# Conv accumulators of VectorE in SBUF instead of PSUM, one add moved from GpSimd to VectorE, and a new split of the 31 taps

## The chip, the cores and the metric

One core of one Trainium2 chip runs the kernel. The metric is device time in microseconds (us). Engines are called PE (TensorE; PEld are its weight loads), DVE (VectorE), ACT (ScalarE), POOL (GpSimd) and SP (SyncE, which issues the DMAs). Every tile has 128 partitions.

## The reference, cut to what matters

Two layers on 512 tokens of width 1024. Layer 0 mixes with a neighbourhood attention and an HGRN2 scan, layer 1 with a conformer convolution; both end with a SwiGLU block. The change touches the convolution alone:

```
u = h @ w1 + b1                                   # 1024 -> 2048
u = u[..., :D_MODEL] * sigmoid(u[..., D_MODEL:])
u = depthwise_conv(u, w_dw, width=31) + b_dw      # 31 taps, one filter per feature
u = silu(layer_norm(u, ln_g, ln_b))
y = u @ w2 + b2
```

## The kernel before

Activations lie transposed: 1024 features are 8 groups of 128 partitions, the 512 tokens run along the free axis. A GEMM in float32 accuracy is made of three fp32r matmuls per 128x128 weight block: high part of the weights by high and low part of the activations, low part of the weights by the high part. Each weight piece (128x1024) comes by DMA into `raw`, ACT copies it into the rounded `whi` (`split_hi`, L280), and POOL computes `wlo = raw - whi` (`split_lo`, L287), which reads two SBUF tiles. `whi` and `wlo` are double buffers; a piece can be split when the GEMM of the piece two before it is done. A GEMM of one piece is 24 matmuls (L326 to L328).

The convolution stage goes over the 8 feature groups k, with semaphores between engine programs whose order is written out by hand:

- PE: the two GEMM pieces of group k+1, then `conv_taps(k)`: TM taps as fp32 matmuls with diagonal weights into bank 4 (L975). `conv_taps(k)` waits for r_done(k-1), that is, until bank 4 has been read for group k-1.
- ACT: two `split_hi` for the next group's pieces, the sigmoid of group k (L1258), TM diagonals (L1266), then TP products of U with one tap weight each (L1273), then the square of the joined row of group k-1 (L1174).
- POOL: two `split_lo` for the next group's pieces, TP-1 adds that sum the products into `pool_sum` (L604, L607), the sum of squares of group k-1 (L569), and at the end `RC[k] = RC[k] + pool_sum` (L613), which waits for DVE's `join_chains(k)`. That one stands in DVE's program behind U of group k+1. So POOL's `split_lo` for the next pieces stand behind that wait.
- DVE: U of group k (L1745: one input in PSUM), `join_chains(k-1)` (L1721), `join_sum(k-2)` (L1734), then TA+TB taps in two alternating chains (L1761 and L1763 the first of each, L1767 the others). The chains are held in PSUM banks 5 and 6, the running sum over groups in bank 7. After the ninth tap comes `join_taps(k-1)` (L1727), which adds bank 4 and releases r_done.

A tap on DVE is `dst = U * weight + dst`: in0 is U in SBUF, in1 is the chain, before the change in PSUM. After group 7 PE computes the layer norm's statistics (L916 to L922) and the rest of the layer follows. After the taps the values are in RC (8 groups, SBUF).

Group 7 is outside the loop and has its own split of the taps, TA7, TB7, TM7, TP7, with more taps on PE.

Of the kernel before, what the change touches and what calls it, by code (L numbers as in the profile page):

```python
# [41 lines left out]
T = 512  # L42
# [12 lines left out]
PAD = TAPS // 2  # L55


TA, TB, TM, TP = 9, 9, 6, 7

TA7, TB7, TM7, TP7 = 6, 6, 12, 7  # L60
assert TA + TB + TM + TP == TAPS and TA7 + TB7 + TM7 + TP7 == TAPS
ALPHA = (2 * 2) ** 0.25
LN_EPS, RMS_EPS = 1e-5, 1e-6
# [24 lines left out]
def build(nc, xT, ctxT, cvec, vecs, ident_d, lvl_d, bias_d, mask_d, w_sc1, wmod, w_in, w_out, w_up, w_dn, cv1, cv2,  # L88
          out):
    fp32, f32r, u8 = mybir.dt.float32, mybir.dt.float32r, mybir.dt.uint8  # L90
    ACT, ALU, AX = mybir.ActivationFunctionType, mybir.AluOpType, mybir.AxisListType

    stack = ExitStack()
    with stack:
# [4 lines left out]
        REST = H0 + 49152  # L99
        TMP = REST + 94336  # L100

        def at(name, shape, offset, dt=fp32):
            return nc.alloc_sbuf_tensor_at(name, [P] + shape, dt, offset=offset)
# [94 lines left out]
        A_lo = at("A_lo", [FC, T], REST + 16384 + 45056, f32r)  # L198
        U = at("U", [2, T + 2 * PAD], REST + 16384)
        RC = at("RC", [8, T], REST + 16384 + 8192)  # L200
        pool_sum = at("pool_sum", [2, T], REST + 45056)
        prod = at("prod", [TP7, T], REST + 49152)
        diag = at("diag", [2, TM, P], REST + 67584)
# [2 lines left out]
        acc = at("acc", [2, T], REST + 114688)  # L206
# [4 lines left out]
        bank = [stack.enter_context(nc.psum_tensor(f"bank{i}", [P, 512], fp32)) for i in range(8)]  # L211


        def sem(name):
# [30 lines left out]
             "r_done", "sq_done", "rs_done", "qs_done", "acc_zero", "st_mean", "st_sq", "ln_vec", "ln_mu", "ln_m2",  # L245
             "ln_var", "ln_v", "ln_l", "ln_rstd", "ln_d", "ln_t", "ln_h", "ln_hi", "ln_lo", "ln_ax", "ln_x")]
        ln_d_pool, ln_t0, ln_h0 = sem("ln_d_pool"), sem("ln_t0"), sem("ln_h0")
        (up_s, up_a, up_hi, up_lo, cv_s, cv_u, cv_pad, cv_a, cv_b, cv_diag, cv_mm, cv_prod, cv_sum, cv_join, cv_rc) = [
            sem(n) for n in ("up_s", "up_a", "up_hi", "up_lo", "cv_s", "cv_u", "cv_pad", "cv_a", "cv_b", "cv_diag",
                             "cv_mm", "cv_prod", "cv_sum", "cv_join", "cv_rc")]  # L250

        HALF = (slice(0, T // 2), slice(T // 2, T))

# [3 lines left out]
        def taps_of(k):  # L257

            return (TA7, TB7, TM7, TP7) if isinstance(k, int) and k == 7 else (TA, TB, TM, TP)
# [235 lines left out]
        def _(pool):  # L495
# [11 lines left out]
            for s in range(NSLOT):  # L507
                if s % 2 == 0 and s // 2 < len(UNITS):
                    w = s // 2
                    t, h = UNITS[w]  # L510
                    _, nl = window(t)
# [3 lines left out]
                    dst = comb[:, w % 2, 0:ROWS * nl * TILE_W].rearrange("p (r c) -> p r c", r=ROWS)  # L515
                    nc.gpsimd.tensor_tensor(dst, bias[:, h, :, off:off + nl * TILE_W], KIND_MASK[t][:],
                                            ALU.add).then_inc(n_comb, 1)
                k = s - 2
                if 0 <= k < NITEM:
                    u, e, d, head, i = hg(k)  # L520
                    pool.wait_ge(g_exp, k + 1)
                    if e == 0:
                        b = EX[:, k % 4]
# [12 lines left out]
                    else:  # L536
                        nb, H = halves(e)
                        b = EX[:, k % 4].rearrange("p c t -> p (c t)").rearrange("p (b two h) -> p b two h", two=2, h=H)
# [5 lines left out]
                k = s - 6  # L544
                if 0 <= k < NITEM and k % 16 == 0:
                    u, e, d, head, i = hg(k)
# [4 lines left out]
                k = s - 8  # L551
# [41 lines left out]
            def cv1_body(it):  # L593
                for b in range(2):
                    k = 2 * it + b
                    if not (isinstance(k, int) and k == 0):
                        split_lo(pool, it + N_CV1 // 4, 2 * b + 2)
                        split_lo(pool, it + N_CV1 // 4, 2 * b + 3)
                    for a in range(taps_of(k)[3] - 1):
                        pool.wait_ge(cv_prod, TP * k + a + 2)  # L600
                        if a == 0:
                            if not (isinstance(k, int) and k < 2):
                                pool.wait_ge(cv_rc, k - 1)
                            ins = nc.gpsimd.tensor_tensor(pool_sum[:, b], prod[:, 0], prod[:, 1], ALU.add)  # L604
                        else:
                            pool.wait_ge(cv_sum, (TP - 1) * k + a)
                            ins = nc.gpsimd.tensor_tensor(pool_sum[:, b], pool_sum[:, b], prod[:, a + 1], ALU.add)  # L607
                        ins.then_inc(cv_sum, 1)
                    if not (isinstance(k, int) and k == 0):
                        sum_sq(2, k + 15)  # L610
                    pool.wait_ge(cv_sum, (TP - 1) * k + taps_of(k)[3] - 1)
                    pool.wait_ge(cv_join, k + 1)
                    nc.gpsimd.tensor_tensor(RC[:, k], RC[:, k], pool_sum[:, b], ALU.add).then_inc(cv_rc, 1)  # L613

            cv1_body(0)
            with pool.Fori(1, 3) as it:
# [679 lines left out]
        def _(dve):  # L1296
            V = nc.vector
# [42 lines left out]
            for kc in range(KC):  # L1340
                dve.wait_ge(sh_in[kc], 16)
                for c in range(2):
                    a_, b_ = sh_acc[:, c], sh_w[:, kc]
                    if kc == 0:
                        ins = V.tensor_scalar(a_, b_, cact[:, 0, c:c + 1], None, ALU.mult)
                    else:
                        dve.wait_ge(sh_done, 2 * kc + c - 1)
                        ins = V.scalar_tensor_tensor(out=a_, in0=b_, scalar=cact[:, kc, c:c + 1], in1=a_,
                                                     op0=ALU.mult, op1=ALU.add)
                    ins.then_inc(sh_done, 1)  # L1350
            dve.wait_ge(sh_mm, 1)
            for j in range(KC + 1):
                if j < KC:
                    dve.wait_ge(mod_done, j + 1)
                    b = vec[:, VEC["b_mod"] + j:VEC["b_mod"] + j + 9:8].unsqueeze(2).broadcast_to([P, 2, 2])
# [23 lines left out]
            for n in range(32):  # L1379
                kind, f = divmod(n, 4)  # L1380
                i, v = n - 4, -1
# [64 lines left out]
            for s in range(NSLOT):  # L1446
# [5 lines left out]
                k = s - 4  # L1452
# [55 lines left out]
                k = s - 6  # L1508
# [75 lines left out]
            def add_up(count, k, src):  # L1584
                dve.wait_ge(r_done, count + 1)
                dve.wait_ge(rs_done, count - k)
                dve.wait_ge(acc_zero, k + 1)
                V.tensor_tensor(acc[:, 0], acc[:, 0], src, ALU.add).then_inc(rs_done, 1)
# [122 lines left out]
            ln(1, XA)  # L1711
            mod_values(1, 40, 48, 10)

            B_CA, B_CB, B_SUM = bank[5], bank[6], bank[7]

            def join_chains(k):

                ta, tb_, _, _ = taps_of(k)
                dve.wait_ge(cv_a, TA * k + ta)
                dve.wait_ge(cv_b, TB * k + tb_)  # L1720
                V.tensor_tensor(RC[:, k], B_CA[:], RC[:, k], ALU.add).then_inc(cv_join, 1)  # L1721

            def join_taps(k):

                dve.wait_ge(cv_rc, k + 1)
                dve.wait_ge(cv_mm, k + 1)
                V.tensor_tensor(RC[:, k], RC[:, k], bank[4][:], ALU.add).then_inc(r_done, 1)  # L1727

            def join_sum(k):

                dve.wait_ge(r_done, k + 17)
                dve.wait_ge(rs_done, k + 14)
                last = isinstance(k, int) and k == 6
                V.tensor_tensor(acc[:, 0] if last else B_SUM[:], B_SUM[:], RC[:, k], ALU.add).then_inc(rs_done, 1)  # L1734

            def conv_body(it):
                for b in range(2):
                    k = 2 * it + b
                    dve.wait_ge(cv_pad, 1)
                    dve.wait_ge(cv_s, k + 1)  # L1740
                    dve.wait_ge(gemm_done, 4 * it + 2 * b + N_CV1 + 2)
                    if not (isinstance(k, int) and k < 2):
                        dve.wait_ge(cv_mm, k - 1)
                        dve.wait_ge(cv_prod, TP * (k - 1))
                    V.scalar_tensor_tensor(out=U[:, b, PAD:PAD + T], in0=bank[2 * b][:],  # L1745
                                           scalar=vec[:, bass.ds(k + VEC["cv_b1"], 1)], in1=tb[:, 2 + b], op0=ALU.add,
                                           op1=ALU.mult).then_inc(cv_u, 1)
                    if not (isinstance(k, int) and k == 0):
                        join_chains(k - 1)
                    if not (isinstance(k, int) and k < 2):  # L1750
                        join_sum(k - 2)
                    dve.wait_ge(cv_u, k + 1)
                    for tap in range(sum(taps_of(k)[:2])):
                        w_ = vec[:, bass.ds(TAPS * k + VEC["cv_wdw"] + tap, 1)]
                        u_ = U[:, b, tap:tap + T]
                        i, in_b = divmod(tap, 2)
                        dst, done, n = (B_CB[:], cv_b, TB) if in_b else (B_CA[:], cv_a, TA)
                        if tap == 0:
                            if not (isinstance(k, int) and k == 0):
                                dve.wait_ge(cv_join, k)  # L1760
                            ins = V.tensor_scalar(dst, u_, w_, vec[:, bass.ds(k + VEC["cv_bdw"], 1)], ALU.mult, ALU.add)  # L1761
                        elif tap == 1:
                            ins = V.tensor_scalar(dst, u_, w_, None, ALU.mult)  # L1763
                        else:
                            dve.wait_ge(done, n * k + i)
                            end = RC[:, k] if in_b and i == taps_of(k)[1] - 1 else dst
                            ins = V.scalar_tensor_tensor(out=end, in0=u_, scalar=w_, in1=dst, op0=ALU.mult, op1=ALU.add)  # L1767
                        ins.then_inc(done, 1)
                        if tap == 8 and not (isinstance(k, int) and k == 0):
                            join_taps(k - 1)  # L1770

            dve.wait_ge(modv_done, 3)
            dve.wait_ge(acc_zero, 3)
            V.tensor_copy(B_SUM[:], acc[:, 0])
            conv_body(0)
            with dve.Fori(1, 3) as it:
                conv_body(it)
            conv_body(3)
            join_chains(7)
            join_sum(6)  # L1780
            join_taps(7)
            ln(2, RC)
            keep(1)
            for m in range(8):
# [84 lines left out]
```

## Time and profile before

| | us |
|---|---|
| median of 3 runs | 1611.27 (1610.49 to 1611.72) |
| profiled execution, its own time | 1611.72 |
| span of its trace | 1609.9 |
| first U of the conv stage (DVE L1745) starts | 990.5 |
| last conv matmul of PE starts, statistics follow | 1143.1 |

The span leaves 1.8 us of the execution's time outside. In a timeline row the first number is the start and the second the time until the last instruction of the row ends; "xN" merges N instructions in a row; the bracket tells how long the engine was idle before it and what released it. Rows of one engine overlap by some 0.1 us, because the next instruction starts before the end of the one before is recorded, so the cost of an instruction is read from start to start.

### The profile page before, as it was taken

The numbers are of one execution on the slowest core, as the hardware profiler recorded it, in microseconds if no ns is written. First come the engines' busy times: TensorE is split into PE (matmuls) and PEld (weight loads), VectorE is DVE, ScalarE is ACT, GpSimd is POOL, SyncE is SP. The second block draws the span as 40 slices with busy tenths as digits, with TensorE's granted clock in tenths as the row PEclk, the third lists the DMA queues.
The fourth block names the chain that finished last, engine by engine and source line by source line (L and its number), as shares of the span: only waits on it lengthen the run. The fifth ranks groups of instructions, "written<-read, shape, count | busy, mean of one in ns | idle before, by whom it ended". The sixth has DMA issues, their size and how long they took to land.

```text
span 1609.9 us, 20025 instructions
## 1 busy us (share of the span) xinstructions
PE 1484.9 (92%) x7052; PEld 1209.1 (75%) x7052; DVE 876.3 (54%) x1204; ACT 577.3 (36%) x979; POOL 776.3 (48%) x481
## 2 busy tenths in 40 slices
PE   8999999889898988999999997888688999999995
PEld 8788887678787857888888875656365888888884
DVE  5555442297888866544452338777687522223224
ACT  1354212354444252222222227454425222232223
POOL 1122323586665554444434446777545444444443
PEclk9999999899999999999999999999899999999998
DMA  9333355200002214454554430111021232233331
GB/s 370 125 111 105 118 174 190 67 1 1 1 1 79 79 66 156 165 201 171 194 192 129 134 107 26 53 52 52 27 69 62 92 101 95 92 103 85 97 93 52
DMA packets 48113, 164.55 MB, mean 102 GB/s; under 512 B 8240, under 2 KB 8496, under 8 KB 47536
## 3 DMA queue, kind: packets, MB, share of 16 engines
q1 hardware_dynamic: 48048, 163.71, 30.0%
q8 instruction: 37, 0.61, 0.2%
q14 instruction: 28, 0.23, 0.0%
HBM read 161.59 MB, written 2.10 MB: 102 GB/s over the span
## 4 chain that ended last, share of the span: by engine, by line
PE 61%; DVE 14%; issue 13%; POOL 7%; ACT 2%; DMA 2%; SPq 1%; POOLq 0%; ACTq 0%; DVEq 0%
PE bank L326 17%; PE bank L327 16%; PE bank L328 16%; POOL wlo L287 6%; DVE EX L1563 2%; PE bank L785 1%; DVE XA L1611 1%; DMA cxin<-in_ctxT 1%; DVE AT L1466 1%; DVE EX L1562 1%; DVE bank L1767 1%; PE bank L975 1%; PE bank L892 1%; DVE lt L1591 1%; PE bank L894 1%
## 5 line engine op out<-in xcount | busy, mean ns | idle before, releaser
L287 POOL TENSOR_TENSOR wlo<-raw,whi 128x1024 fp32r<-128x1024 f32 x190 | 462.2, 2435 | 657.0 <-ACT whi L280 657.0
L280 ACT ACTIVATE whi<-raw 128x1024 fp32r<-128x1024 f32 x190 | 201.5, 1060 | 768.6 <-PE bank L328 685.6
L326 PE MATMUL bank<-h_hi,whi 128*128 128x512 f32 x1048 | 417.9, 399 | 25.0 <-POOL wlo L287 25.0
L327 PE MATMUL bank<-h_lo,whi 128*128 128x512 f32 x1048 | 414.0, 395 | 0.0
L328 PE MATMUL bank<-h_hi,wlo 128*128 128x512 f32 x1048 | 413.4, 395 | 0.0
L326 PEld LDWEIGHTS bank<-h_hi,whi 128*128 128x128 f32 x1048 | 200.4, 191 | 72.1 <-issue 16.9
L328 PEld LDWEIGHTS bank<-h_hi,wlo 128*128 128x128 f32 x1048 | 200.5, 191 | 42.8
L327 PEld LDWEIGHTS bank<-h_lo,whi 128*128 128x128 f32 x1048 | 200.9, 192 | 41.2
L1674 DVE TENSOR_TENSOR tb<-tb,bank 128x512 f32<-128x512 f32 x44 | 30.3, 688 | 238.1 <-PE bank L328 218.0
L326 PE MATMUL bank<-A_hi,whi 128*128 128x512 f32 x352 | 137.8, 391 | 1.4 <-POOL wlo L287 1.4
L328 PE MATMUL bank<-A_hi,wlo 128*128 128x512 f32 x352 | 137.6, 391 | 0.0
L327 PE MATMUL bank<-A_lo,whi 128*128 128x512 f32 x352 | 137.5, 391 | 0.0
L1676 DVE TENSOR_TENSOR A_lo<-tb,A_hi 128x512 f32 (+1 forms) x44 | 97.2, 2210 | 45.8 <-ACT A_hi L1233 45.8
L1574 DVE SCALAR_TENSOR_TENSOR XA<-bank,mod,XA 128x512 f32<-128x512 f32 x32 | 24.0, 750 | 175.2 <-PE bank L328 173.4
L354 DVE SCALAR_TENSOR_TENSOR mod_acc<-mod_blk,cact,mod_acc 128x1024 f32<-128x1024 f32 x70 | 107.7, 1539 | 7.3 <-DMA mod_blk<-in_wmod 5.8
L326 PEld LDWEIGHTS bank<-A_hi,whi 128*128 128x128 f32 x352 | 66.5, 189 | 15.4 <-POOL wlo L287 1.5
L327 PEld LDWEIGHTS bank<-A_lo,whi 128*128 128x128 f32 x352 | 66.5, 189 | 13.8
L328 PEld LDWEIGHTS bank<-A_hi,wlo 128*128 128x128 f32 x352 | 66.4, 189 | 13.9
L1767 DVE SCALAR_TENSOR_TENSOR bank<-U,vec,bank 128x512 f32<-128x512 f32 x114 | 76.4, 753 | 0.0
L785 PE MATMUL bank<-EX 128*128 128x128 f32 x448 | 65.3, 290 | 11.2 <-DVE AT L1466 8.5
L785 PEld LDWEIGHTS bank<-EX 128*128 128x128 f32 x448 | 56.4, 198 | 21.0 <-DVE AT L1466 13.3
L1582 DVE TENSOR_TENSOR acc<-acc,tb 128x512 f32<-128x512 f32 x28 | 63.1, 2254 | 3.9 <-ACT tb L1174 3.5
(259 smaller groups left out, 2323.6 us busy)
## 6 DMA issues: line engine op xcount, KB each, us to landing
raw<-in_w_up SPq DMA_DIRECT2D x88, 512.0 KB, 3.4
mod_blk<-in_wmod SPq DMA_DIRECT2D x80, 512.0 KB, 4.2
raw<-in_w_in SPq DMA_DIRECT2D x32, 512.0 KB, 3.9
raw<-in_w_dn SPq DMA_DIRECT2D x32, 448.0 KB, 3.4
raw<-in_cv SPq DMA_DIRECT2D x24, 512.0 KB, 3.2
raw<-in_w_dn SPq DMA_DIRECT2D x16, 512.0 KB, 3.5
sc_w<-in_w_sc SPq DMA_DIRECT2D x8, 512.0 KB, 10.2
sh_w<-in_wmod SPq DMA_DIRECT2D x8, 512.0 KB, 10.1
```

Of the source, the lines that this page charges most:

```text
L280: nc.scalar.activation(whi[:, j % 2], raw[:, j], ACT.Copy).then_inc(hi_done, 1)
L287: nc.gpsimd.tensor_tensor(wlo[:, j % 2], raw[:, j], whi[:, j % 2].bitcast(fp32), ALU.subtract).then_inc(lo_done, 1)
L326: nc.tensor.matmul(dst, w_h, rhs_hi[:, kc, 0:cols], start=(first and i == 0), stop=False)
L327: nc.tensor.matmul(dst, w_h, rhs_lo[:, kc, 0:cols], start=False, stop=False)
L328: mm = nc.tensor.matmul(dst, w_l, rhs_hi[:, kc, 0:cols], start=False, stop=(last and i == n - 1))
L354: nc.vector.scalar_tensor_tensor(out=dst[:], in0=blk[:, j], scalar=c_, in1=dst[:], op0=ALU.mult, op1=ALU.add).then_inc(blk_done, 1)
L785: mm = nc.tensor.matmul(b_[:, c * P:(c + 1) * P], x_, x_, start=True, stop=True)
L1563: V.tensor_tensor(b[:, :, :, H:2 * H], v_[:, :, :, H:2 * H], r_, ALU.subtract).then_inc(g_sub, 1)
L1582: V.tensor_tensor(acc[:, 1], acc[:, 1], tb[:, 0], ALU.add).then_inc(qs_done, 1)
L1674: V.tensor_tensor(tb[:, 2 + b], tb[:, b], bank[2 * b + 1][:], ALU.mult).then_inc(up_a, 1)
L1676: V.tensor_tensor(A_lo[:, k], tb[:, 2 + b], A_hi[:, k].bitcast(fp32), ALU.subtract).then_inc(up_lo, 1)
L1767: ins = V.scalar_tensor_tensor(out=end, in0=u_, scalar=w_, in1=dst, op0=ALU.mult, op1=ALU.add)
```

## The change

The split of the taps goes from (DVE 9+9, PE 6, products 7) to (9+8, 6, 8), in group 7 from (6+6, 12, 7) to (5+5, 12, 9). Both DVE chains are now accumulated in SBUF: chain A in RC[k] itself, chain B in the new double buffer `chain_b`. The running sum goes back to `acc[:, 0]` in SBUF (`add_up`). POOL no longer adds `pool_sum` into RC; DVE does. The joins of group k-1 are four DVE instructions, placed after taps 2, 5, 8 and 11 of group k (in group 7 after 1, 3, 6 and 8), and all of them stand behind U of group k. POOL's first add of group k now waits for the join of `pool_sum` of group k-2.

```
-TA, TB, TM, TP = 9, 9, 6, 7
-TA7, TB7, TM7, TP7 = 6, 6, 12, 7
+TA, TB, TM, TP = 9, 8, 6, 8
+TA7, TB7, TM7, TP7 = 5, 5, 12, 9
...
+        chain_b = at("chain_b", [2, T], REST + 40960)
...
-                                pool.wait_ge(cv_rc, k - 1)
+                                pool.wait_ge(cv_join, 2 * k - 2)
...
-                    pool.wait_ge(cv_sum, (TP - 1) * k + taps_of(k)[3] - 1)
-                    pool.wait_ge(cv_join, k + 1)
-                    nc.gpsimd.tensor_tensor(RC[:, k], RC[:, k], pool_sum[:, b], ALU.add).then_inc(cv_rc, 1)
...
-            B_CA, B_CB, B_SUM = bank[5], bank[6], bank[7]
...
+            def join(k, b, step):
+                rc = RC[:, k]
+                if step == 0:
+                    ta, tb_, _, tp = taps_of(k)
+                    dve.wait_ge(cv_a, TA * k + ta)
+                    dve.wait_ge(cv_b, TB * k + tb_)
+                    V.tensor_tensor(rc, rc, chain_b[:, b], ALU.add).then_inc(cv_join, 1)
+                elif step == 1:
+                    dve.wait_ge(cv_join, 2 * k + 1)
+                    dve.wait_ge(cv_sum, (TP - 1) * k + taps_of(k)[3] - 1)
+                    V.tensor_tensor(rc, rc, pool_sum[:, b], ALU.add).then_inc(cv_join, 1)
+                elif step == 2:
+                    dve.wait_ge(cv_join, 2 * k + 2)
+                    dve.wait_ge(cv_mm, k + 1)
+                    V.tensor_tensor(rc, rc, bank[4][:], ALU.add).then_inc(r_done, 1)
+                else:
+                    add_up(k + 16, 2, rc)
...
-                    if not (isinstance(k, int) and k == 0):
-                        join_chains(k - 1)
-                    if not (isinstance(k, int) and k < 2):
-                        join_sum(k - 2)
...
-                        dst, done, n = (B_CB[:], cv_b, TB) if in_b else (B_CA[:], cv_a, TA)
+                        dst, done, n = (chain_b[:, b], cv_b, TB) if in_b else (RC[:, k], cv_a, TA)
...
-                            end = RC[:, k] if in_b and i == taps_of(k)[1] - 1 else dst
-                            ins = V.scalar_tensor_tensor(out=end, in0=u_, scalar=w_, in1=dst, op0=ALU.mult, op1=ALU.add)
+                            ins = V.scalar_tensor_tensor(out=dst, in0=u_, scalar=w_, in1=dst, op0=ALU.mult, op1=ALU.add)
-                        if tap == 8 and not (isinstance(k, int) and k == 0):
-                            join_taps(k - 1)
-            dve.wait_ge(modv_done, 3)
-            dve.wait_ge(acc_zero, 3)
-            V.tensor_copy(B_SUM[:], acc[:, 0])
+                        at_ = (1, 3, 6, 8) if isinstance(k, int) and k == 7 else (2, 5, 8, 11)
+                        if tap in at_ and not (isinstance(k, int) and k == 0):
+                            join(k - 1, (b + 1) % 2, at_.index(tap))
...
-            join_chains(7)
-            join_sum(6)
-            join_taps(7)
+            for step in range(3):
+                join(7, 1, step)
```

## Rows read from the trace of the kernel before

**Rows 1.** The page, part 1: busy us and share of the span, instructions.

```profile
PE 1484.9 (92%) x7052; PEld 1209.1 (75%) x7052; DVE 876.3 (54%) x1204; ACT 577.3 (36%) x979; POOL 776.3 (48%) x481
```

**Rows 2.** Waits in 1018 to 1100 us: engine, line, awaited; us in total, times, longest.

```profile
PE bank L326 <- POOL wlo L287: 9.1, 4, 2.5
```

**Rows 3.** Timeline of DVE, one group of the loop.

```profile
1023.34 0.75 DVE L1745 SCALAR_TENSOR_TENSOR U<-bank,vec,tb 128x512 f32<-128x512 f32 x1 [6.08 <-ACT tb L1258]
1024.00 0.68 DVE L1721 TENSOR_TENSOR RC<-bank,RC 128x512 f32 x1
...
1025.20 0.81 DVE L1761 TENSOR_SCALAR bank<-U,vec 128x512 f32<-128x512 f32 x1
...
1026.56 4.70 DVE L1767 SCALAR_TENSOR_TENSOR bank<-U,vec,bank 128x512 f32<-128x512 f32 x7
...
1043.67 0.75 DVE L1745 SCALAR_TENSOR_TENSOR U<-bank,vec,tb 128x512 f32<-128x512 f32 x1 [5.89 <-ACT tb L1258]
```

**Rows 4.** Timeline of POOL, the same stretch.

```profile
1024.83 1.28 POOL L613 TENSOR_TENSOR RC<-RC,pool_sum 128x512 f32<-128x512 f32 x1 [4.55 <-DVE RC L1721]
1026.06 4.71 POOL L287 TENSOR_TENSOR wlo<-raw,whi 128x1024 fp32r<-128x1024 f32 x2
```

**Rows 5.** Timeline of PE, the same stretch.

```profile
1021.05 5.31 PE L975 MATMUL bank<-U,diag 128*128 128x512 f32 x12
1028.48 0.50 PE L326 MATMUL bank<-h_hi,whi 128*128 128x512 f32 x1 [2.12 <-POOL wlo L287]
```

**Rows 6.** Timeline of ACT, the same stretch.

```profile
1021.25 1.06 ACT L280 ACTIVATE whi<-raw 128x1024 fp32r<-128x1024 f32 x1 [4.38 <-PE bank L328]
1022.21 0.67 ACT L1258 ACTIVATE tb<-bank,vec 128x512 f32<-128x512 f32 x1
```

**Rows 7.** Instructions of line 1767: duration ns min/median/max, first and last start.

```profile
L1767 DVE SCALAR_TENSOR_TENSOR bank<-U,vec,bank x114: 746/754/758, 992.7 to 1131.2; 128x512 f32<-128x512 f32 x114
```

**Rows 8.** Groups of POOL by form, 985 to 1145 us.

```profile
L607 POOL TENSOR_TENSOR pool_sum<-pool_sum,prod 128x512 f32<-128x512 f32 x40 | 51.5, 1287 | 4.4
L287 POOL TENSOR_TENSOR wlo<-raw,whi 128x1024 fp32r<-128x1024 f32 x14 | 32.9, 2376 | 0.0
L604 POOL TENSOR_TENSOR pool_sum<-prod 128x512 f32<-128x512 f32 x8 | 10.3, 1288 | 1.9 <-ACT prod L1273 1.9
L569 POOL TENSOR_TENSOR acc<-acc,tb 128x512 f32<-128x512 f32 x7 | 9.0, 1282 | 0.0
```

**Rows 9.** Timeline of DVE and of POOL in the layer norm behind the stage.

```profile
1153.37 1.77 DVE L1591 SCALAR_TENSOR_TENSOR lt<-RC,norm,rstd_a 128x512 f32<-128x512 f32 x1
1155.06 1.77 DVE L1611 TENSOR_TENSOR RC<-RC,tb 128x512 f32<-128x512 f32 x1
...
1152.65 3.63 POOL L561 TENSOR_TENSOR h_lo<-tb,h_hi 128x512 fp32r<-128x512 f32 x2 [12.43 <-ACT h_hi L1196]
```

**Rows 10.** Timeline of DVE and of POOL where two weight splits run.

```profile
1189.03 2.86 DVE L1582 TENSOR_TENSOR acc<-acc,tb 128x512 f32<-128x512 f32 x1
1191.81 0.74 DVE L1574 SCALAR_TENSOR_TENSOR XA<-bank,mod,XA 128x512 f32<-128x512 f32 x1
...
1186.20 5.13 POOL L287 TENSOR_TENSOR wlo<-raw,whi 128x1024 fp32r<-128x1024 f32 x2 [9.32 <-ACT whi L280]
```

**Rows 11.** Timeline of DVE, an SBUF to SBUF TENSOR_SCALAR with POOL idle.

```profile
1180.92 0.88 DVE L1650 TENSOR_SCALAR XA<-XA,norm 128x512 f32<-128x512 f32 x2
```

**Rows 12.** Timelines of DVE and PE: first U, last join ahead of PE's last taps.

```profile
990.53 0.75 DVE L1745 SCALAR_TENSOR_TENSOR U<-bank,vec,tb 128x512 f32<-128x512 f32 x1 [4.46 <-ACT tb L1258]
...
1129.94 0.69 DVE L1727 TENSOR_TENSOR RC<-RC,bank 128x512 f32<-128x512 f32 x1
...
1130.77 12.94 PE L975 MATMUL bank<-U,diag 128*128 128x512 f32 x24 [5.33 <-DVE RC L1727]
```

**Rows 13.** Windows of PE: stretch, length, busy (instructions), granted clock, DMA.

```profile
1028.48:1041.05 12.57, 12.57 (x48) 0.86 0.26 83
1130.77:1143.70 12.93, 12.93 (x25) 0.81 0.11 39
```

More of the change, by code:

```diff
@@ L247, in build @@
         ln_d_pool, ln_t0, ln_h0 = sem("ln_d_pool"), sem("ln_t0"), sem("ln_h0")
-        (up_s, up_a, up_hi, up_lo, cv_s, cv_u, cv_pad, cv_a, cv_b, cv_diag, cv_mm, cv_prod, cv_sum, cv_join, cv_rc) = [
+        (up_s, up_a, up_hi, up_lo, cv_s, cv_u, cv_pad, cv_a, cv_b, cv_diag, cv_mm, cv_prod, cv_sum, cv_join) = [
             sem(n) for n in ("up_s", "up_a", "up_hi", "up_lo", "cv_s", "cv_u", "cv_pad", "cv_a", "cv_b", "cv_diag",
-                             "cv_mm", "cv_prod", "cv_sum", "cv_join", "cv_rc")]
+                             "cv_mm", "cv_prod", "cv_sum", "cv_join")]
         HALF = (slice(0, T // 2), slice(T // 2, T))
@@ L1712, in _ @@
             mod_values(1, 40, 48, 10)
-            B_CA, B_CB, B_SUM = bank[5], bank[6], bank[7]
[L1716 to L1734, printed above, removed]
+            def join(k, b, step):
[15 more added lines that the diff above has]
+                    add_up(k + 16, 2, rc)
             def conv_body(it):
@@ L1756, in conv_body @@
                         i, in_b = divmod(tap, 2)
-                        dst, done, n = (B_CB[:], cv_b, TB) if in_b else (B_CA[:], cv_a, TA)
+                        dst, done, n = (chain_b[:, b], cv_b, TB) if in_b else (RC[:, k], cv_a, TA)
                         if tap == 0:
-                            if not (isinstance(k, int) and k == 0):
-                                dve.wait_ge(cv_join, k)
                             ins = V.tensor_scalar(dst, u_, w_, vec[:, bass.ds(k + VEC["cv_bdw"], 1)], ALU.mult, ALU.add)
```

## The prediction

> **What bounds the kernel now.** I read the page first: TensorE is busy for 1484.9 of 1609.9 us [rows 1], so in most stages another engine costs nothing. The change lies in one stage, the convolution over 8 feature groups, so everything else is read there. The waits show that even in this stage PE is the engine that the rest serves, but it does wait: four times in 1018 to 1100 us, 9.1 us in all, for the first weight split [rows 2]. The timelines of one group tell why. PE's six tap matmuls start at 1021.05 and end at 1026.36; the next GEMM starts at 1028.48 [rows 5]. ACT had the sigmoid done at 1022.88 [rows 6], DVE makes U at 1023.34 and the join of the chains at 1024.00 [rows 3], POOL has waited 4.55 us for that join, adds pool_sum at 1024.83 and only then splits the weights at 1026.06 [rows 4]. DVE takes 20.33 us from U to U (1023.34 to 1043.67) and has 5.89 us of it idle [rows 3]. So before the change DVE is not the bound; it has 14.4 us of work per group. PE's clock was granted at 0.86 of its full 2.4 GHz over the 48 GEMM matmuls behind the 2.12 us wait [rows 5, 13].
>
> **What decides: where the chains are held.** The 114 taps that read U from SBUF and the chain from PSUM all take 746 to 758 ns [rows 7], although POOL was busy beside them with 14 weight splits, 48 adds of products and 7 adds of squares, each with two SBUF inputs [rows 8]. DVE instructions with two SBUF inputs behave otherwise. In the layer norm behind the stage one such instruction takes from 1153.37 to the next start at 1155.06, 1.69 us, while POOL runs 128x512 subtractions whose pair takes 3.63 us [rows 9]; beside weight splits of 128x1024 it is 2.78 us (1189.03 to 1191.81) [rows 10]. With one tap at (4.70 - 0.75) / 6 = 0.66 us from start to start and a join at (1025.20 - 1024.00) / 2 = 0.60 us [rows 3], one 128x512 POOL instruction holds DVE up for 1.69 - 0.66 = 1.03 us, and one split for 2.78 - 0.60 = 2.18 us. The rows are those of DVE and POOL taking turns, one instruction each.
>
> The change turns all 15 chained taps of a group, two of the three adds that make RC, and the running sum into instructions with two SBUF inputs. That is its main price.
>
> **Part by part.** I sum DVE's program from U of group 0 (990.53) to the start of the join that frees bank 4 for PE's last twelve taps (1129.94 before) [rows 12]. That stretch is 139.4 us before. What follows it, 12.94 us of taps and then the statistics, does not change, and what is ahead of it does not either.
>
> DVE's own work after, without any hold-up:
> - U 0.66 (1023.34 to 1024.00) [rows 3].
> - The first tap of each chain is a TENSOR_SCALAR, into PSUM 1.36 us for both (1025.20 to 1026.56) [rows 3]. Into SBUF the nearest row is 0.88 us for two, with the start-to-start at 0.40 [rows 11]. I take 0.80 for both; the other end is 1.36, which adds 0.56 x 8 = 4.5 us.
> - 15 chained taps (one fewer than before) at 0.658: 9.87.
> - Four joins at 0.60: 2.40 (three before: chains, taps, sum; the add of pool_sum comes over from POOL).
>
> That is 13.73 for each of groups 1 to 6, 82.4 together; group 0 has no join, 11.33; group 7 up to the join in question is U, two first taps, five chained taps and two joins, 0.66 + 0.80 + 3.29 + 1.20 = 5.95. Sum 99.7 us.
>
> POOL's instructions in the stretch: 14 splits (two per group 1 to 7); product adds are now TP-1 = 7 for seven groups, 49, and in group 7 eight, of which 7 fall ahead of the join; 6 sums of squares. That is 14 x 2.18 = 30.5 and 62 x 1.03 = 63.9, together 94.4 us of hold-up, if every POOL instruction meets DVE at work on two SBUF inputs. I take them all, because DVE then has no idle time: a group lasts 13.73 + 8 x 1.03 + 2 x 2.18 = 26.3 us, while POOL's ten instructions need 8 x 1.69 + 2 x 2.78 = 19.1 and lie behind U by their data (products) or behind the third join (squares, then splits). The other end is no hold-up at all, which rows 7 would bear out only for PSUM operands.
>
> So the stretch comes to 99.7 + 94.4 = 194.1 us against 139.4: +54.7 us.
>
> **The other edits.** Taking L613 off POOL ends the wait of 4.55 us and the 2.12 us of PE behind it [rows 4, 5]. Worked out alone, with the clock: a group of PE work at full clock is 12.57 x 0.86 = 10.8 for the GEMM and 5.31 for the taps, 16.1 us, against 20.33. That gain is covered here by DVE: at 26.3 us a group, PE waits about 10 us for r_done instead. ACT gets one more product of 128x512 per group and two in group 7, in idle time (it waits 4.38 us in one row) [rows 6]. The moved splits free `raw` sooner within a group, but SP's loads only follow the period of the stage. Behind the third join of a group are, on ACT, the square, two `split_hi` of 1.06 and the sigmoid of 0.67 [rows 6], about 3.5 us, then the two splits on POOL; DVE still has 8 taps and a join there, so U of the next group is not late. In the tail, the eight product adds of group 7 need 8 x 1.69 = 13.5 us and run out near the join, under PE's 12.94 us [rows 12]: nothing. The removed copy of acc into bank 7 stood in front of a 4.46 us idle time of DVE [rows 12]: nothing.
>
> **The sum.** 1611.72 (the profiled execution; the median of the runs shown is 1611.27) + 54.7 = 1666.4 us.
>
> **Rivals.**
> - *POOL keeps DVE out for its whole instruction.* Then each costs its recorded duration, 1.28 and 2.376 us [rows 8]: 62 x 1.28 + 14 x 2.376 = 112.6, the stretch is 212.3, and the time 1684.6. Against it: start-to-start of 1.69 us in rows 9 leaves room for 1.03 only. The Trainium skill, "SBUF — State Buffer", section "SBUF: two separate sides", has this rule: the pair of SBUF ports that VectorE and GpSimd share is an exclusive lock, and whichever starts first has it for the whole instruction while the other fully blocks. The trace agrees with the blocking (1.69 us for an instruction of 0.66), not with its full length.
> - *DVE slips in two instructions per POOL instruction*, for example in the gaps between product adds that depend on one another. Half the hold-up, 47.2: stretch 146.9, +7.5, time 1619. For it: such dependent adds beside two-input DVE work have no row. Against: rows 9 and 10.
> - *The gain wins* (the other side). The hold-up hits little, and removing L613 makes PE the bound at 16.1 us a group. From U of group 1 to U of group 7, six groups, PE then saves about 6 x (20.33 - 16.1) = 25, plus some 3 us of shorter DVE work at both ends: 1584. It decides where the stretch falls under 139.4: hold-up under 39.7 of the 94.4 us, 42% of what the rows give. Rows 9 and 10 speak against it.
> - *PE's clock stays low* because PE now idles about a third of the time. At 1.2 GHz a group of PE work is 2 x 16.1 = 32.2 us, above 26.3, which adds 6 x 5.9 = 35: 1702. Against: after a wait of 5.33 us the clock was 0.81 over 12.93 us [rows 12, 13], so it came back.
>
> **How the numbers follow.** The forecast has 0.70, the full-length block 0.10, two for one 0.09, the gain 0.07, the low clock 0.04. The forecast's own spread is some 12 us each way: the first taps (+4.5), and hold-ups of POOL instructions that meet U or the third join, which have one SBUF input (down to 8 x 1.3 = 10 lower). The range 1638 to 1690 holds the first two, 0.80, and leaves room under the forecast for some POOL instructions that meet no DVE work. A change of under 0.2%, some 3 us, can't be told from none in this kernel. Only the two-for-one case comes near it, so faster 0.07, same 0.02, slower 0.91.
>
> **What would show it.** In the trace after: L1767 instructions with a mean of 1.3 us or more instead of 0.754, many near 1.77 and some near 2.8; DVE without idle time inside the stage, U to U near 26 us; POOL's product adds longer than 1.29; no POOL wait for a join ahead of the splits; PE waiting for DVE's third join instead of for `wlo`; the stage some 55 us longer and nothing changed outside it. I am wrong if the taps stay near 0.75 us, or if DVE waits for ACT or PE inside the stage.

## The result and the profile after

| | before | after |
|---|---|---|
| median, us | 1611.41 (1610.49 to 1611.72, 4 runs) | 1666.36 (1666.24 to 1666.89, 4 runs) |
| span of the trace | 1609.9 | 1663.5 |
| stage: first U to the join ahead of PE's last taps | 990.53 to 1129.94, 139.4 | 989.10 to 1184.25, 195.2 |

The changed kernel is slower by a ratio of 1.0339, 95% interval 1.0325 to 1.0353. The forecast was 1666.4 us. Over all 27 executions of it, those beside the experiments included, the median is 1666.3 us and the range 1660.6 to 1670.5.

The page of the changed kernel, part 1 and the clock line of part 2 (busy us and share; granted clock in tenths over 40 slices):

```profile
PE 1492.3 (90%) x7052; PEld 1211.3 (73%) x7052; DVE 965.9 (58%) x1202; ACT 582.4 (35%) x988; POOL 803.9 (48%) x482
...
PEclk9999999899999999999999998888779999999998
```

The same clock line of the kernel before:

```profile
PEclk9999999899999999999999999999899999999998
```

DVE went from 876.3 to 965.9 us busy with two instructions fewer, PE hardly moved (compare [rows 1]). The clock falls to 8 and 7 tenths from 998 to 1248 us: that is the stage, where PE now waits, and the slice behind it.

The timeline of DVE, one group of the loop (answers to [rows 3]):

```profile
1038.60 0.74 DVE L1740 SCALAR_TENSOR_TENSOR U<-bank,vec,tb 128x512 f32<-128x512 f32 x1
1039.67 0.55 DVE L1750 TENSOR_SCALAR RC<-U,vec 128x512 f32 x1 [0.34 <-DVE U L1740]
1040.14 0.48 DVE L1752 TENSOR_SCALAR chain_b<-U,vec 128x512 f32<-128x512 f32 x1
...
1041.80 1.79 DVE L1755 SCALAR_TENSOR_TENSOR chain_b<-U,vec,chain_b 128x512 f32<-128x512 f32 x1
1043.51 1.78 DVE L1755 SCALAR_TENSOR_TENSOR RC<-U,vec,RC 128x512 f32 x1
...
1053.58 0.68 DVE L1727 TENSOR_TENSOR RC<-RC,bank 128x512 f32 x1
1054.18 0.74 DVE L1755 SCALAR_TENSOR_TENSOR chain_b<-U,vec,chain_b 128x512 f32<-128x512 f32 x1
...
1058.44 2.83 DVE L1755 SCALAR_TENSOR_TENSOR chain_b<-U,vec,chain_b 128x512 f32<-128x512 f32 x1
1061.20 2.87 DVE L1755 SCALAR_TENSOR_TENSOR RC<-U,vec,RC 128x512 f32 x1
...
1065.31 0.74 DVE L1740 SCALAR_TENSOR_TENSOR U<-bank,vec,tb 128x512 f32<-128x512 f32 x1
```

U to U is 26.71 us (1038.60 to 1065.31), forecast 26.3, before 20.33. DVE has no idle time in it but 0.34 us in front of the first tap. The same tap instruction takes 0.74 us where POOL is idle (1054.18, in POOL's idle time of 2.53 us below), 1.74 to 1.79, or 2.83 to 2.87 us. From start to start a held tap costs 1.71 us (1041.80 to 1043.51) beside a 128x512 instruction of POOL and 2.76 us (1058.44 to 1061.20) beside a split. What it is beside shows in the timeline of POOL in the same stretch (answers to [rows 4]):

```profile
1043.12 9.99 POOL L608 TENSOR_TENSOR pool_sum<-pool_sum,prod 128x512 f32<-128x512 f32 x6
1055.64 2.33 POOL L570 TENSOR_TENSOR acc<-acc,tb 128x512 f32<-128x512 f32 x1 [2.53 <-ACT tb L1172]
1057.93 5.58 POOL L288 TENSOR_TENSOR wlo<-raw,whi 128x1024 fp32r<-128x1024 f32 x2
```

L613 and its wait are gone; POOL's last six product adds of a group take 9.99 us, where the last five took 6.77 before; the two splits take 5.58 instead of 4.71. The timeline of PE (answers to [rows 5]) and the waits of 985 to 1200 us (engine, line, awaited; us in total, times, longest; answer to [rows 2]), and last the same wait of the kernel before over its own stage, 985 to 1160 us:

```profile
1027.55 7.53 PE L973 MATMUL bank<-U,diag 128*128 128x512 f32 x12 [10.00 <-DVE RC L1727]
...
1054.31 7.80 PE L973 MATMUL bank<-U,diag 128*128 128x512 f32 x12 [8.32 <-DVE RC L1727]
```

```profile
PE bank L973 <- DVE RC L1727: 66.8, 7, 16.7
...
PE bank L327 <- POOL wlo L288: 3.6, 1, 3.6
```

```profile
PE bank L326 <- POOL wlo L287: 15.2, 6, 4.2
```

PE's wait for the split has all but gone, as the change makes it possible (3.6 us once instead of 15.2 in six), and 66.8 us of waiting for DVE's third join have come. The groups of instructions in the stage (busy us, mean ns | idle before; answers to [rows 7] and [rows 8]):

```profile
L1755 DVE SCALAR_TENSOR_TENSOR chain_b<-U,vec,chain_b 128x512 f32<-128x512 f32 x53 | 72.5, 1367 | 0.0
L1755 DVE SCALAR_TENSOR_TENSOR RC<-U,vec,RC 128x512 f32 x32 | 45.3, 1417 | 0.0
L1755 DVE SCALAR_TENSOR_TENSOR RC<-U,vec,RC 128x512 f32<-128x512 f32 x28 | 41.4, 1478 | 0.0
L1586 DVE TENSOR_TENSOR acc<-acc,RC 128x512 f32<-128x512 f32 x7 | 16.6, 2374 | 0.0
```

```profile
L608 POOL TENSOR_TENSOR pool_sum<-pool_sum,prod 128x512 f32<-128x512 f32 x49 | 76.8, 1567 | 5.5
L288 POOL TENSOR_TENSOR wlo<-raw,whi 128x1024 fp32r<-128x1024 f32 x14 | 39.0, 2803 | 0.0
L605 POOL TENSOR_TENSOR pool_sum<-prod 128x512 f32<-128x512 f32 x8 | 14.3, 1787 | 38.9 <-ACT prod L1271 38.9
```

The 113 chained taps take (72.5 + 45.3 + 41.4) / 113 = 1.41 us on average against 0.754. Of the 161 DVE instructions between 989.1 and 1184.3 us, I counted 14 of over 2 us, which is the number of splits, 61 of 1.3 to 2 us, where 62 were forecast, and 86 of under 0.95. That makes one long DVE instruction for each instruction of POOL (the 62nd add, at 1183.92, met its tap only behind the last join): they take turns. POOL is held up too: its product adds take 1567 ns on average instead of 1287 [rows 8]. The end of the stage (answers to [rows 12]):

```profile
989.10 0.75 DVE L1740 SCALAR_TENSOR_TENSOR U<-bank,vec,tb 128x512 f32<-128x512 f32 x1 [5.19 <-ACT tb L1256]
```

```profile
1184.25 0.67 DVE L1727 TENSOR_TENSOR RC<-RC,bank 128x512 f32<-128x512 f32 x1
```

```profile
1185.07 12.41 PE L973 MATMUL bank<-U,diag 128*128 128x512 f32 x24 [16.74 <-DVE RC L1727]
```

### The profile page after: what moved, and what is told of

Read it like the earlier page. It is cut to its first block, busy times and chain, and to the rows that moved or that the text cites. A ratio compares the mean times of both kernels' runs of the same rounds, so it can differ in the third digit from the quotient of the medians.

```text
span 1663.5 us, 20070 instructions
## 1 busy us (share of the span) xinstructions
PE 1492.3 (90%) x7052; PEld 1211.3 (73%) x7052; DVE 965.9 (58%) x1202; ACT 582.4 (35%) x988; POOL 803.9 (48%) x482
## 4 chain that ended last, share of the span: by engine, by line
PE 55%; DVE 19%; issue 16%; POOL 5%; DMA 2%; ACT 1%; SPq 1%; DVEq 0%; POOLq 0%; ACTq 0%
PE bank L327 14%; PE bank L328 14%; PE bank L329 14%; POOL wlo L288 5%; DVE RC L1755 3%; DVE chain_b L1755 2%; DVE EX L1561 2%; PE bank L783 1%; DVE XA L1609 1%; DVE AT L1464 1%; DMA cxin<-in_ctxT 1%; DVE EX L1560 1%; PE bank L890 1%; PE bank L892 1%; PE bank L891 1%
## 5 line engine op out<-in xcount | busy, mean ns | idle before, releaser
L288 POOL TENSOR_TENSOR wlo<-raw,whi 128x1024 fp32r<-128x1024 f32 x190 | 467.1, 2461 | 656.6 <-ACT whi L281 656.6
L328 PEld LDWEIGHTS bank<-h_lo,whi 128*128 128x128 f32 x1048 | 198.8, 190 | 41.4 <-issue 1.2
L973 PE MATMUL bank<-U,diag 128*128 128x512 f32 x108 | 63.9, 756 | 66.8 <-DVE RC L1727 66.8
L973 PEld LDWEIGHTS bank<-U,diag 128*128 128x128 f32 x108 | 25.9, 248 | 101.8 <-DVE RC L1727 52.6
L1755 DVE SCALAR_TENSOR_TENSOR RC<-U,vec,RC 128x512 f32 (+1 forms) x60 | 86.7, 1445 | 0.0
L608 POOL TENSOR_TENSOR pool_sum<-pool_sum,prod 128x512 f32<-128x512 f32 x49 | 76.8, 1567 | 5.5
```

The costliest lines, as they stand in the source:

```text
L288: nc.gpsimd.tensor_tensor(wlo[:, j % 2], raw[:, j], whi[:, j % 2].bitcast(fp32), ALU.subtract).then_inc(lo_done, 1)
L328: nc.tensor.matmul(dst, w_h, rhs_lo[:, kc, 0:cols], start=False, stop=False)
L973: mm = nc.tensor.matmul(bank[4][:], m_, U[:, b, ta + tb_ + a:ta + tb_ + a + T], start=(a == 0), stop=(a == tm - 1))
L1755: ins = V.scalar_tensor_tensor(out=dst, in0=u_, scalar=w_, in1=dst, op0=ALU.mult, op1=ALU.add)
```

## The experiments

Times are medians, ratios are to the kernel before, measured between runs on the same chip. "After" is the changed kernel.

### Where the chains are held

**a_chains_psum**: after, with both chains back in PSUM.

```
-dst, done, n = (chain_b[:, b], cv_b, TB) if in_b else (RC[:, k], cv_a, TA)
+dst, done, n = (bank[7][:], cv_b, TB) if in_b else (bank[5 + b][:], cv_a, TA)
...
+end = RC[:, k] if in_b and i == taps_of(k)[1] - 1 else dst
...
-V.tensor_tensor(rc, rc, chain_b[:, b], ALU.add).then_inc(cv_join, 1)
+V.tensor_tensor(rc, bank[5 + b][:], rc, ALU.add).then_inc(cv_join, 1)
```

Not shown: the first tap of chain B waits for the chain of the group before, since bank 7 is single, and the running sum of group 6 moves behind the taps of group 7.

> The changed kernel with both DVE chains back in PSUM (chain A in banks 5 and 6 by turns, chain B in bank 7, its last tap into RC); the add of pool_sum on DVE, the split of the taps, the joins' places and the running sum in SBUF stay as changed. If the price is turn-taking of DVE instructions with two SBUF inputs and POOL's, then the taps are back at 0.75 us, only two instructions of a group can be held up, a group needs about 14.3 + 0 to 3.2 us on DVE against 16.1 on PE, and since POOL has no wait ahead of its splits any more, the time comes out below the kernel before: 1595 us, 1585 to 1606. If the price lies in the moved add, the joins' new places or the new split, it stays above 1650.

Measured: 1588.9 us, ratio 0.9865 (0.9834 to 0.9897). The 105 taps into PSUM are back at 744 ns (line groups of DVE), with POOL adding products beside them:

```profile
L1757 DVE SCALAR_TENSOR_TENSOR bank<-U,vec,bank 128x512 f32<-128x512 f32 x105 | 72.6, 744 | 0.0
```

All the rest of the change together, so its moved add, its join places, its split and the running sum in SBUF, is worth 22 us of gain.

**b_chains_sbuf**: the kernel before, with the chains alone moved into SBUF.

```
-B_CA, B_CB, B_SUM = bank[5], bank[6], bank[7]
+B_CA, B_CB, B_SUM = chain[:, 0], chain[:, 1], bank[7]
```

> The kernel before with nothing changed but the two DVE chains, which are held in two SBUF tiles instead of banks 5 and 6. L613 stays on POOL, the old split and join places stay, the running sum stays in bank 7. Turn-taking: DVE's own work per group 13.8 us; POOL has 6 product adds, the sum of squares, L613 and 2 splits, so 8 x 1.03 + 2 x 2.18 = 12.6 us of hold-up, 26.4 us a group, stretch 192, time 1664 us, 1652 to 1672: the place of the chains alone makes the whole loss. If the moved add, the running sum or the split had a part in it, it stays under 1640.

Measured: 1664.9 us, ratio 1.0343 (1.0323 to 1.0362), the whole loss of the change by this edit. U to U is 26.0 us in its timeline (1058.71 to 1084.75), where 26.4 were forecast. The trace has one thing more (timeline of DVE, then of POOL):

```profile
1061.72 2.57 DVE L1764 TENSOR_SCALAR chain<-U,vec 128x512 f32<-128x512 f32 x1
...
1061.47 5.05 POOL L288 TENSOR_TENSOR wlo<-raw,whi 128x1024 fp32r<-128x1024 f32 x2
```

The first tap of chain B has one SBUF input, and still the split holds it up: 2.57 us, where the same TENSOR_SCALAR from SBUF to SBUF took 0.48 us in the trace after (1040.14), with POOL idle. Its starts are 2.49 us apart (1061.72 to 1064.21) instead of 0.40, so it pays 2.09 us, as a chained tap does. Into PSUM it took 0.75 us beside a split (1046.25 in the trace before). So two SBUF inputs are not the whole condition: this one-input instruction is held up as well when its output is in SBUF. In the kernel after, POOL was idle at that place and nothing of this showed.

### The rest of the change

**b_add_moved**: the kernel before, with L613 taken off POOL and put on DVE.

```
-pool.wait_ge(cv_join, k + 1)
-nc.gpsimd.tensor_tensor(RC[:, k], RC[:, k], pool_sum[:, b], ALU.add).then_inc(cv_rc, 1)
...
+V.tensor_tensor(RC[:, k], RC[:, k], pool_sum[:, b], ALU.add).then_inc(cv_rc, 1)   # DVE, behind tap 2
```

> The kernel before with nothing changed but the add of pool_sum into RC, which goes from POOL (L613) to DVE, behind tap 2 of the next group (and in group 7 bank 4's join goes from tap 8 to tap 4). Chains and running sum stay in PSUM. POOL no longer waits for a join ahead of its splits, so PE's wait of 2.1 to 2.5 us and the low clock behind it go: a group at 16.1 to 17 us instead of 19.8, time 1588 us, 1580 to 1600. If that wait was worth nothing, 1611.

Measured: 1585.1 us, ratio 0.9846 (0.9828 to 0.9864). PE waits for a split once in the stage, 0.20 us, where it waited 15.2 us in six waits before, and it is busy without a gap at full clock over the loop (timeline of PE; then a window of 50 us: length, busy of PE, PEld, DVE, ACT, POOL, clock, DMA):

```profile
999.23 0.49 PE L326 MATMUL bank<-h_hi,whi 128*128 128x512 f32 x1 [0.20 <-POOL wlo L287]
```

```profile
1030.00:1080.00 50.00, 50.00 (x186) 34.72 (x185) 47.53 (x74) 29.93 (x56) 43.69 (x29) 1.00 0.21 74
```

**a_old_split**: after, with the old split of the taps.

```
-TA, TB, TM, TP = 9, 8, 6, 8
+TA, TB, TM, TP = 9, 9, 6, 7
-TA7, TB7, TM7, TP7 = 5, 5, 12, 9
+TA7, TB7, TM7, TP7 = 6, 6, 12, 7
```

> The changed kernel with the old split of the taps (9+9, 6, 7 and 6+6, 12, 7). One more tap of 0.66 us on DVE and one fewer product add with its 1.03 us of hold-up in seven groups: -0.4 x 7 = -2.6, and up to 2 fewer hold-ups in group 7: 1662 us, 1659 to 1665. If taps on DVE cost their mean in the trace after (1.42 us), it rises by 7 x 0.4 to 1669.

Measured: 1663.5 us (1659.9 to 1666.1), ratio 1.0324 (1.0300 to 1.0347). The difference from after is within the scatter of its own runs; the trace is clearer: U to U is 26.36 us (1063.90 to 1090.26) against 26.7, the 0.4 us that was expected. A rise to 1669 is ruled out.

### What a hold-up is

**a_chain_a_psum**: after, with chain A alone in PSUM.

```
-dst, done, n = (chain_b[:, b], cv_b, TB) if in_b else (RC[:, k], cv_a, TA)
+dst, done, n = (chain_b[:, b], cv_b, TB) if in_b else (bank[5 + b][:], cv_a, TA)
```

Not shown: the first join adds the bank to `chain_b`, so it has one SBUF input instead of two, and the running sum of group 6 moves behind the taps of group 7.

> The changed kernel with chain A alone in PSUM (banks 5 and 6 by turns), chain B in SBUF. Turn-taking: while POOL holds DVE's next chain B tap up for 1.03 us (2.18 at a split), a chain A tap of 0.66 us goes by beside it if it comes first in order, so a hold-up shrinks to about 0.37 (1.52): 62 x 0.37 + 14 x 1.52 = 44 instead of 94 us, first taps 2.5 us longer, time 1666 - 50 + 2.5 = 1619 us, 1610 to 1632. If a POOL instruction costs DVE the same however many of its taps have two SBUF inputs, it stays at 1666. If PE's clock or the waits of PE for r_done were the cost, no figure follows from halving.

Measured: 1613.7 us (1605.6 to 1620.6, 10 runs), ratio 1.0022 (1.0000 to 1.0043). Its timeline of DVE:

```profile
1057.34 0.74 DVE L1755 SCALAR_TENSOR_TENSOR bank<-U,vec,bank 128x512 f32<-128x512 f32 x1
1058.00 1.12 DVE L1755 SCALAR_TENSOR_TENSOR chain_b<-U,vec,chain_b 128x512 f32<-128x512 f32 x1
1059.04 0.74 DVE L1755 SCALAR_TENSOR_TENSOR bank<-U,vec,bank 128x512 f32<-128x512 f32 x1
```

The tap into PSUM takes 0.66 us from start to start and is not held up; the next one, in SBUF, takes 1.04 (1058.00 to 1059.04), so it waited 0.38, where 0.37 was expected. Together they are 1.70 us, the time of one single two-input tap in the trace after. The hold-up runs in POOL's time, and DVE can fill it with work that needs no second SBUF input.

**a_sum_psum**: after, with the running sum alone in PSUM.

```
-add_up(k + 16, 2, rc)
+V.tensor_tensor(acc[:, 0] if last else bank[7][:], bank[7][:], rc, ALU.add).then_inc(rs_done, 1)
```

> The changed kernel with only the running sum over groups back in bank 7 (one of 18 DVE instructions of a group with two SBUF inputs has one). In the trace after, that add takes 2.37 us on average instead of 0.7. Cost per POOL instruction (turns): the split that met it meets the next tap instead, so the time falls by no more than the 0.6 us that now runs beside a hold-up, seven times: 1662 to 1666.5 us. Cost per DVE instruction: it falls by 7 x 1.7 = 12 us, to 1654.

Measured: 1661.9 us (1661.5 to 1666.4), ratio 1.0325 (1.0291 to 1.0360). The sum's own instruction fell from 2374 ns to 685, and the taps took over what it had paid (line groups of DVE; chain B was at 1367 ns after):

```profile
L1758 DVE SCALAR_TENSOR_TENSOR chain_b<-U,vec,chain_b 128x512 f32<-128x512 f32 x53 | 83.4, 1573 | 0.0
...
L1732 DVE TENSOR_TENSOR bank<-bank,RC 128x512 f32<-128x512 f32 x6 | 4.1, 685 | 0.0
```

U to U fell from 26.7 to 26.1 us (1037.89 to 1063.99): the 0.6 us of the sum's own work, which now runs beside a hold-up, and not the 1.7 us by which its recorded duration fell. The cost goes by POOL's instructions, not by DVE's. The mean of a DVE line in the profile would have promised 12 us for this edit. The time alone says less: it rules 1654 us out, but its interval reaches up to the kernel after.

**a_pool_writes**: after, with POOL's product adds replaced by fills, which read nothing.

```
-nc.gpsimd.tensor_tensor(pool_sum[:, b], pool_sum[:, b], prod[:, a + 1], ALU.add)
+nc.gpsimd.tensor_tensor(msq[:, b], neg_half[:], neg_half[:], ALU.add)      # 4 columns
+nc.gpsimd.memset(pool_sum[:, b], 0.0)
```

> The changed kernel, with POOL's 57 product adds left out and as many fills of pool_sum with zero put in their place (same semaphores, plus one tiny add of 4 columns each that carries the wait), so RC lacks the products. Fills read nothing from SBUF. If DVE is held up by POOL's reads: only splits and sums of squares hold it up, 14 x 2.18 + 6 x 1.03 = 36.7 us, the stretch is 99.7 + 37 = 137, time 1609 us, 1600 to 1618, with taps at 0.75 us beside the fills. If POOL's writes hold DVE up as well, it stays above 1640.

Measured: 1609.4 us, ratio 0.9994 (0.9975 to 1.0012). Timelines of DVE and of POOL in it:

```profile
1046.55 0.74 DVE L1757 SCALAR_TENSOR_TENSOR chain_b<-U,vec,chain_b 128x512 f32<-128x512 f32 x1
...
1047.88 0.74 DVE L1757 SCALAR_TENSOR_TENSOR chain_b<-U,vec,chain_b 128x512 f32<-128x512 f32 x1
...
1056.67 2.83 DVE L1757 SCALAR_TENSOR_TENSOR RC<-U,vec,RC 128x512 f32 x1
```

```profile
1046.63 0.53 POOL L606 MEMSET pool_sum<- 128x512 f32 x1
1047.23 0.78 POOL L609 TENSOR_TENSOR msq<-neg_half 128x4 f32<-128x4 f32 x1
1047.95 0.52 POOL L610 MEMSET pool_sum<- 128x512 f32 x1
...
1056.15 5.60 POOL L288 TENSOR_TENSOR wlo<-raw,whi 128x1024 fp32r<-128x1024 f32 x2
```

Taps beside a fill (1046.63 to 1047.16, 1047.95 to 1048.47) take 0.74 us; beside the splits they take 2.83 as ever. U to U is 19.52 us (1043.37 to 1062.89); 13.7 + 1.03 + 2 x 2.18 and the 0.41 in front of the first tap give 19.5. The Trainium skill, "SBUF — State Buffer", section "Who interferes with whom", says that a VectorE instruction with two SBUF inputs contends with a GpSimd instruction that reads SBUF and not with one that only writes it; this trace agrees, with 0.74 us beside a fill.

**a_pool_copies**: after, with the product adds replaced by scalings, which read one input.

```
-nc.gpsimd.tensor_tensor(pool_sum[:, b], pool_sum[:, b], prod[:, a + 1], ALU.add)
+nc.gpsimd.tensor_tensor(msq[:, b], neg_half[:], neg_half[:], ALU.add)      # 4 columns
+nc.gpsimd.tensor_scalar(pool_sum[:, b], prod[:, a + 1], 2.0, None, ALU.mult)
```

> The changed kernel with POOL's 57 product adds replaced by as many scalings of one product (one SBUF input instead of two, same semaphores, plus one tiny add of 4 columns each that carries the wait), so RC holds a wrong part of the products. If a POOL instruction keeps DVE out for as long as it reads, one input of 512 columns holds it for half as long, 0.5 us instead of 1.03: 56 x 0.5 = 29 us less, 1637 us, 1628 to 1648. If only two-input instructions hold DVE up: 1609. If any reading instruction holds it up alike: 1666.

Measured: 1638.8 us, ratio 1.0165 (1.0144 to 1.0186). The time is the expected one, the way to it only in part. Timelines of DVE and of POOL:

```profile
1044.80 1.10 DVE L1757 SCALAR_TENSOR_TENSOR RC<-U,vec,RC 128x512 f32 x1
1045.82 0.74 DVE L1757 SCALAR_TENSOR_TENSOR chain_b<-U,vec,chain_b 128x512 f32<-128x512 f32 x1
...
1050.91 0.75 DVE L1742 SCALAR_TENSOR_TENSOR U<-bank,vec,tb 128x512 f32<-128x512 f32 x1 [2.01 <-ACT tb L1258]
```

```profile
1043.64 2.59 POOL L610 TENSOR_SCALAR pool_sum<-prod 128x512 f32<-128x512 f32 x1
```

A held tap costs 1.02 us (1044.80 to 1045.82), so 0.36 of hold-up, not the 0.5 expected, and several taps pass per scaling. But the scalings themselves take up to 2.59 us, POOL becomes the bound, its splits come late, and U waits 2.01 us for the sigmoid behind them. So one input holds DVE up for less than two, and by how much in the whole is not settled by this run.

### Where the gain is

Since b_add_moved beats both kernels, two versions go on from it. **c_tail** changes group 7, **c_tail_tm5** the other groups as well.

```
-TA7, TB7, TM7, TP7 = 6, 6, 12, 7
+TA7, TB7, TM7, TP7 = 7, 7, 9, 8          # c_tail, and bank 4 is freed behind tap 3
...
-TA, TB, TM, TP = 9, 9, 6, 7
+TA, TB, TM, TP = 9, 9, 5, 8              # c_tail_tm5 only
```

> The kernel with only the add moved (b_add_moved, 1585 us), in which group 7 has the split 7+7 on DVE, 9 on PE, 8 products instead of 6+6, 12, 7, and its bank 4 is freed after tap 3 instead of 4. PE's taps of group 7 are the last work of the stage: three fewer at 0.86 us are 2.6 us, and 0.66 us from the earlier release; DVE's two more taps and POOL's one more add are done before PE is. 1582 us, 1578 to 1586. If the stage's end is set by POOL's product adds of group 7 instead, no gain or a loss of up to 2 us.

> c_tail with 5 taps on PE and 8 products in groups 0 to 6 instead of 6 and 7. PE is the bound of a group at 16.1 us, DVE needs 15.2: one tap less on PE saves up to 0.86 us a group, but POOL then has 7 adds, a sum of squares and two splits, 15.5 us: 7 x 0.5 = 3.5 us less than c_tail, 1578 us, 1575 to 1584. If POOL becomes the bound (its splits late for PE's next GEMM), it is no faster than c_tail.

Measured: c_tail 1579.2 us, ratio 0.9805 (0.9789 to 0.9821); c_tail_tm5 1583.3 us, ratio 0.9839 (0.9817 to 0.9861). PE's last taps took 9.65 us in c_tail instead of 13.49 in b_add_moved: 3.8 us less, where 2.6 were expected, since their mean granted clock was 0.82 instead of 0.78. From the first U to the end of those taps the stage takes 122.8 us instead of 127.3. c_tail_tm5 was expected 3.5 us below c_tail and came out 4 us above it. With 5 taps on PE a group takes 15.7 us, against 16.1 from one block of PE's taps to the next in c_tail. POOL is busy for 48.51 of 50 us and DVE for all 50.00 (window 1030 to 1080; columns as above), and U follows the last tap without a wait, so DVE needs 15.7 us where 15.2 were expected; its add of pool_sum, with two SBUF inputs, takes 1.45 us there (1054.52). The rival had the outcome right (no faster than c_tail). Its reason, POOL as the bound, is shown in part: PE waited 2.16 us for a split at the first group, but 0.3 us at most in the loop, where DVE is as full as POOL, and this run does not tell which of the two sets the 15.7 us. At the end PE waited 6.01 us for DVE, against 2.64 in c_tail (timeline of PE), and the same nine taps took 10.86 us instead of 9.65.

```profile
1030.00:1080.00 50.00, 49.55 (x188) 34.81 (x187) 50.00 (x74) 31.12 (x54) 48.51 (x33) 1.00 0.19 63
```

```profile
1004.27 0.49 PE L326 MATMUL bank<-h_hi,whi 128*128 128x512 f32 x1 [2.16 <-POOL wlo L287]
```

```profile
1104.75 10.86 PE L972 MATMUL bank<-U,diag 128*128 128x512 f32 x18 [6.01 <-DVE RC L1730]
```

## Why the prediction was right

- **The bound before and the price of L613.** Right: with the wait gone and the chains left in PSUM the time falls by 26 us, to 1585.1 (b_add_moved); the prediction's number for the gain without the hold-up was 1584.
- **Chains in SBUF are held up by POOL, one instruction each by turns.** Shown by b_chains_sbuf and a_chains_psum from both sides, by the counts of 14 and 61 long instructions, and by a_sum_psum, in which the hold-up moved on to the next tap.
- **The sizes.** Forecast 1.03 and 2.18 us of hold-up; measured 1.71 - 0.66 = 1.05 at the first of a row of adds, 1.01 at most others (1.67 from start to start), and 2.76 - 0.66 = 2.10 at a split. The sum of 94.4 us stands against 195.2 less DVE's own work of 99.7 and 2.7 that the sum missed (next point), so 92.8.
- **What the sum missed.** In front of the first tap DVE waits for U to be written: 1.07 us from U to tap instead of 0.66 (1038.60 to 1039.67). Before the change a join stood there and hid it. It costs 0.41 in the four groups inside the loop and 0.12 in the other four, 2.1 us that I had costed at nothing. The two first taps took 0.87 us (0.47 and 0.40) instead of 0.80, 0.6 us more in eight groups. Of these 2.7 us the smaller hold-ups gave 1.6 back; the stage came out at 195.2 instead of 194.1 us. Outside the stage the execution profiled after was 1.4 us earlier at the first U, and PE's last taps took 12.41 us instead of 12.94. So the two traces differ by 53.6 us in span, the medians by 55.0, and the forecast was 54.7: that 1666.4 agrees with 1666.36 to a tenth is luck, in steps that hold to one or two us each and executions that scatter by several.
- **The rivals.** A block for the whole instruction would make a held tap 1.28 + 0.66 = 1.94 us; it took 1.67 to 1.71. The Trainium skill, "SBUF — State Buffer", section "SBUF: two separate sides", has the rule of an exclusive lock for the whole instruction. The traces agree in that DVE is fully blocked by a two-input instruction, and differ in length: here DVE loses 1.01 to 1.05 us to one that takes 1.28 by itself, some 0.25 us less, and the measurement decides. Two DVE instructions per POOL instruction did not occur in the adds that depend on one another. The gain did exist but was covered: DVE's 26.7 us a group lie over PE's 16.1. The lower clock came, PE's six taps took 7.53 and 7.80 us behind waits of 10.00 and 8.32 instead of 5.31 [rows 5], at a granted clock of 0.72 and 0.69 (windows of PE: length, busy, clock, DMA), but all of it in time in which PE would have waited. Behind PE's last taps the rest of the kernel took 466.0 us, and 466.2 before, although the clock was at 7 tenths there in the slice from 1206 us.

```profile
1027.55:1035.08 7.53, 7.53 (x13) 0.72 0.16 52
1054.31:1062.11 7.80, 7.80 (x13) 0.69 0.05 11
```

## What to carry to other kernels

Before moving a DVE accumulator from PSUM to SBUF, count the instructions with two SBUF inputs that it makes, and the TENSOR_SCALARs from SBUF to SBUF (one was held up like a tap in b_chains_sbuf), and the instructions with SBUF inputs that POOL runs at the same time: as long as DVE has no other work to put beside them, each POOL instruction adds most of its own duration to DVE's program. Such a cost goes by POOL's count, so freeing one DVE instruction of many gains its own 0.6 us and none of the hold-up, while alternating with PSUM operands hides most of it. And where an engine's program has a wait ahead of work that another engine needs (POOL's add ahead of the splits), moving the waiting instruction to an engine with slack was worth 26 us here, and 31 with a shorter tail.

## What the runs showed of the hardware that I had not expected

GpSimd fills of 128x512 (0.52 us) ran beside two-input VectorE taps without lengthening them (0.74 us), but a GpSimd add of four columns took 0.72 us there in the median instead of 0.20, as it waited for the running tap, and 1.32 to 1.39 six times, across two VectorE instructions (for example at 1053.07 in a_pool_writes). So the turns are not strict on GpSimd's side: it could be passed by two VectorE instructions. A GpSimd scaling with one SBUF input took 1.49 us in the gap where DVE had no taps and up to 2.59 us beside two-input taps, more than the 1.28 us of a two-input add [rows 8].
